# Weight transfers of 1 MB cut into four transfers of 32 partitions each, in an eight-core decoder layer

## The chip, the cores and the metric

The kernel runs as one program on the 8 cores of one Trainium2 chip. The metric is the device time in microseconds (us) of the slowest core, from the program's start to its end. Every core computes its own 32 of the 256 tokens and reads all the weights itself; the cores exchange nothing.

The engines of a core are named as in the profile: PE is TensorE (PEld its weight load), DVE is VectorE, ACT is ScalarE, POOL is GpSimd, SP is SyncE. SP computes nothing here: it issues transfers from HBM into the on-chip memory of 128 partitions, and waits until a buffer is free. Sixteen DMA engines carry the transfers of all issuers. A transfer from SP goes into queue q1 of the profile, one from POOL into q0, one from ACT into q10.

## The reference

One decoder layer over `x` of shape (1, 256, 1024), in float32:

```python
h = rms_norm(x, mix_norm_w)
proj = h @ w_in                       # 1024 x 5640: aq ak av mq mk mv mo mi mf ga gm
...
attn = moba_attention(qa, ka, va)     # 8 heads x 64, one block of 256: causal softmax attention
qk = silu(causal_depthwise_conv(concat([mq, mk]), conv_w, conv_b))
...                                   # mLSTM of 4 heads x 128 on qk, mv and the gates mi, mf
# both branches go through w_attn_branch / w_mlstm_branch, are gated by ga, gm and summed, then w_out
# peer_ffn: product keys choose 16 of 128*128 experts for each of 8 heads and each token
q = (hf @ w_query).reshape(T, PEER_HEADS, PEER_KEY_DIM)
s1 = einsum('thd,hnd->thn', q1, keys_1); s2 = einsum('thd,hnd->thn', q2, keys_2)
...                                   # top 16 of each, top 16 of the 256 sums, softmax -> expert, g
u = w_down[ec]
a = jax.nn.gelu(jnp.einsum('cd,chkd->chk', xc, u), approximate=False)
vv = w_up[ec]
return jnp.einsum('chk,chkd->cd', gc * a, vv)
```

What matters below: all dense weights together are 19 chunks of 2 MB, and after them each core fetches, for its 32 tokens and 8 heads, 16 experts each: 4096 rows of 8 KB, another 33.5 MB.

## The kernel before, in words

The weights stand in HBM as `weights[n, i]`, 19 chunks `n` of two halves `i`. A half is 128 rows of 2048 float32, 8 KB for each partition, 1 MB in all, one stretch of HBM. The buffer `ring` has room for 6 chunks (`RING = 6`, 16 KB per partition and chunk). Chunk `n` goes to place `n % 6`. The order is `CHUNKS`: mk, mq, mv, ak, aq, av, mo, ga, ga, gm, gm, wab, wmb, wo, wo and four of wq.

SP issues all weight transfers in a fixed order written out by hand (L268 to L286). In `chunk(n)` it waits first until the old content of the place has been used, which is until the two `wlo` subtractions of the chunk's last unit are done (mk, mv, ak, av: L260, L261) or until PE has gone through the chunk (`own_done`, L263). Then it issues two transfers (L265), one for each half. Each half has its semaphore, `raw<place>_<half>`, which rises by 16 when the transfer has landed. The first six chunks wait for nothing. After the first three of them come six small transfers (`gbias`, `con4`, `sel4`, `smask`, twice `angles`); the keys (`keysT`, 1 MB, L281) come ahead of the last two chunks.

Those who wait for a half are ACT, which rounds the mk, mv, ak and av weights to a high part (`whi`, L366 and L390), and PE, which multiplies the others directly (`own_chunk`, L915). A chunk of the first kind is two units of three products (L883, L885).

After the choice of experts, POOL issues 29 gathers of 1 MB (L348: 128 rows of 8 KB, one for each partition) and 9 gathers of pieces of the last three (L351). They go into the same ring buffer, which now counts as 12 slots of 1 MB, and are issued as slots come free. DVE makes the dot products of the down half (L847), ACT the gelu (L469), DVE a weighting matrix (L837), and PE the sum of the up half (L1117). The result leaves in two stores of 64 partitions, 64 KB each (L284, L473).

Of the kernel before, what the change touches and what calls it, by code (L numbers as in the profile page):

```python
# [54 lines left out]
UE = CE // 2  # L55
UNIT_COLS = UE // KD
BLOCKS = {_n: 2 if _n in BRANCH or _n == "mq" else 1 for _n, _ in OWN_ORDER}
RING = 6
# [24 lines left out]
PIECES = [("down", LAST + k, 0, D) for k in range(3)] + [("up", LAST + k, D, D) for k in range(2)]  # L83
PIECES += [("col%d" % j, GATHERS - 1, D + COLS * j, COLS) for j in range(GH)]
SPREADS = 3
FILL = {LAST - 3: (512,), LAST - 2: (512, 512), LAST - 1: (512,) * 5, LAST: (256,)}
GF = 32
GHALF = 64
# [9 lines left out]
def build(nc, a, out):  # L98
# [5 lines left out]
    def S(name):  # L104
        if name not in sems:
            sems[name] = keep.enter_context(nc.semaphore(name))
        return sems[name]

    def sb(name, shape, dt=f32):
        return keep.enter_context(nc.sbuf_tensor(name, shape, dt))  # L110
# [18 lines left out]
    with keep:  # L129
        ring = sb("ring", [128, RING, CE])  # L130
# [95 lines left out]
        last_rows = vmf[:, 482:482 + len(PIECES)].bitcast(u32)  # L226
        spread = vmf[:, 512:512 + SPREADS * OWN].rearrange("p (i t) -> p i t", i=SPREADS)

        def const(name):
            at, w = CON[name]  # L230
            return con[:, at:at + w]
# [4 lines left out]
        def bank(name):  # L236
            return misc[:, MISC[name] % 2, :]

        def own_place(o):  # L240
            return kv[:, 1, :] if o % 3 == 2 else own[:, o % 3, :]

        def raw_unit(u):
            n = INDEX[KV_ORDER[u // 2]]
            return ring[:, n % RING, UE * (u % 2):UE * (u % 2) + UE]
# [7 lines left out]
        @blk.sync  # L253
        def _(sp):
            def chunk(n):
                if n >= RING:
                    old = CHUNKS[n - RING]
                    if old[0] in KV:
                        u = 2 * KV_ORDER.index(old) + 2
                        sp.wait_ge(S("lo_dve"), u)  # L260
                        sp.wait_ge(S("lo_pool"), u)  # L261
                    else:
                        sp.wait_ge(S("own_done"), OWN_ORDER.index(old) + 1)  # L263
                for i in range(2):
                    sp.dma_start(ring[:, n % RING, UE * i:UE * i + UE], a["weights"][n, i]).then_inc(  # L265
                        S("raw%d_%d" % (n % RING, i)), 16)

            sp.dma_start(xT[:], a["xT"]).then_inc(S("x_loaded"), 16)  # L268
            for n in range(3):
                chunk(n)  # L270
            sp.dma_start(gbias[:], a["gbias"]).then_inc(S("gates_loaded"), 16)
            sp.dma_start(con4, a["con4"]).then_inc(S("gates_loaded"), 16)
            sp.dma_start(sel4, a["sel4"]).then_inc(S("gates_loaded"), 16)
            sp.dma_start(smask[0:OWN], a["smask"]).then_inc(S("con_loaded"), 16)
            sp.wait_ge(S("angles_blank"), 2)
            for i in range(2):
                sp.dma_start(angles[AD * i:AD * i + ROT], a["angles"]).then_inc(S("con_loaded"), 16)
            for n in range(3, len(CHUNKS)):
                if CHUNKS[n] == ("wq", 2):
                    sp.wait_ge(S("st_done"), 1)  # L280
                    sp.dma_start(mkbuf[:, 0:2 * PH * NK], a["keysT"]).then_inc(S("keys_loaded"), 16)  # L281
                chunk(n)
            sp.wait_ge(S("result0"), 1)
            sp.dma_start(out[0:64], result[0:64]).then_inc(S("stored0"), 16)  # L284
            sp.wait_ge(S("stored0"), 16)
            sp.wait_ge(S("stored1"), 16)  # L286
# [69 lines left out]
        def _(act):  # L356
# [6 lines left out]

            def hi(u):
                n = INDEX[KV_ORDER[u // 2]]
                act.wait_ge(S("raw%d_%d" % (n % RING, u % 2)), 16 * (n // RING + 1))  # L366
                if u >= 2:
                    act.wait_ge(S("unit_done"), u - 1)
                    act.wait_ge(S("lo_dve"), u - 1)
                    act.wait_ge(S("lo_pool"), u - 1)  # L370
                A(whi[:, u % 2, :], raw_unit(u), ACT.Copy).then_inc(S("w_hi"), 1)  # L371
# [15 lines left out]
                act.wait_ge(S("x_weighted"), k + 1)  # L387
                A(xhi[:, k, :], xw[:, k, :], ACT.Copy).then_inc(S("x_hi"), 1)

            act.wait_ge(S("raw0_0"), 16)  # L390
            for i in range(2):
                half = slice(UE // 2 * i, UE // 2 * i + UE // 2)
                A(whi[:, 0, half], raw_unit(0)[:, half], ACT.Copy).then_inc(S("w_hi0"), 1)
# [2 lines left out]
            act.wait_ge(S("x_loaded"), 16)  # L396
            A(scr[:], xTf, ACT.Square).then_inc(S("x_squared"), 1)
            hi(1)
            root("r", rcol[:], bank("r")[:, T:T + 2 * TT])
            root("r", rb[:], bank("r")[:, 0:T])  # L400
            hi(2)
            hi(3)
            to_turn("mq")
            hi(4)
# [72 lines left out]
        def _(dve):  # L477
# [353 lines left out]
            def weigh(i):  # L831

                grp, k = divmod(i, TOPK)
                dve.wait_ge(S("gelu"), i + 1)
                if i >= SPREADS:
                    dve.wait_ge(S("up_done"), i - SPREADS + 1)
                V.tensor_scalar(spread[:, i % SPREADS, :], const("sel"), acted[:, i:i + 1], g[:, grp, k:k + 1], ALU.mult, ALU.mult).then_inc(S("spread"), 1)  # L837

# [16 lines left out]
        def _(pe):  # L855
# [48 lines left out]
            def own_chunk(name, j=0):  # L904

                o, n = OWN_ORDER.index((name, j)), INDEX[name, j]
                if o == 2:
                    pe.wait_ge(S("kv_taken"), 7)
                if o >= 3:
                    pe.wait_ge(S("own_taken"), o - 2)  # L910
                slices = 4 if name in BRANCH else KD
                w = ring[:, n % RING, :].rearrange("p (k b j c) -> p k j b c", k=slices, j=GH, c=128)
                for k in range(slices):
                    if k % (slices // 2) == 0:
                        pe.wait_ge(S("raw%d_%d" % (n % RING, 2 * k // slices)), 16 * (n // RING + 1))  # L915
                    if name == "wab":
                        acts = [aT[:, k, :]]
                    elif name == "wmb":
                        acts = [hm[:, 1, OWN * k:OWN * k + OWN]]
                    elif name == "wo":  # L920
                        acts = [yT[:, 0, k, :]]
                    elif name == "wq":
                        acts = [h2[:, k, :]]
                    elif name == "mq":
                        acts = [hown[:, k, 0:OWN], hown[:, k, OWN:]]
                    else:
                        acts = [hown[:, k, OWN:]]
                    for i, x in enumerate(acts):
                        at = slice(128 * i, 128 * i + 128 * w.shape[3])
                        for t in range(GH):  # L930
                            last = mm(own_place(o)[OWN * t:OWN * t + OWN, at], x, w[:, k, t], start=k == 0 and i == 0, stop=k == slices - 1 and i == len(acts) - 1)  # L931
                last.then_inc(S("own_done"), 1)
# [30 lines left out]
            unit_low(1)  # L963
            pe.wait_ge(S("hown_ready"), 1)
            own_chunk("mq")
            unit(2)
            pe.wait_ge(S("ident_ready"), GH)
            turn("mq")
            for u in (3, 4, 5):
                unit(u)  # L970
            pe.wait_ge(S("gates_read"), 1)
            own_chunk("aq")

            pe.wait_ge(S("rotary_weighted"), 2)
# [15 lines left out]
            filled(mm(use("qss")[:, 0:PAIRS * OWN], headmean[:], qn[:, 1, :], start=True, stop=True))  # L990
            unit(7)
            own_chunk("mo")
            pe.wait_ge(S("q_normed"), 1)
            filled(mm(use("qrot")[:, 0:PAIRS * OWN], rot[:], qn[:, 0, :], start=True, stop=True))
# [14 lines left out]
            for i in range(2):  # L1009
                dst = use("S%d" % i)  # L1010
                rows = slice(AD * i, AD * i + AD)
# [39 lines left out]
            for h in range(AH):  # L1051
                i, j = h % 2, h // 2
# [53 lines left out]
            for i in range(GATHERS):  # L1106
# [6 lines left out]
                for j in range(GH):  # L1113
                    if i == GATHERS - 1:
                        pe.wait_ge(S("col%d_of%d" % (j, i)), 16)
                    at = D + COLS * j
                    last = mm(acc[OWN * j:OWN * j + OWN, :], spread[:, i % SPREADS, :], gring[:, slot, at:at + COLS], start=False, stop=i == GATHERS - 1)  # L1117
                    if i == GATHERS - 1 and j % 2:
                        last.then_inc(S("half_done"), 1)
                if i < GATHERS - 1:  # L1120
                    last.then_inc(S("up_done"), 1)
                for n in FILL.get(i, ()):
                    mm(bank("sc0")[:, 0:n], ident[:], xwf[:, 0:n], start=True, stop=True)  # L1123
# [78 lines left out]
```

## Time and profile before

| what | value |
|---|---|
| median of 3 runs | 238.33 us (238.2 to 238.62) |
| the profiled execution's own time | 238.17 us |
| span of its slowest core (core 6) | 236.3 us |
| spans of all cores | 233.9 to 236.3 us |
| PE busy | 152.4 us (64%) |
| DVE busy | 144.2 us (61%) |
| POOL busy | 78.6 us (33%) |
| ACT busy | 56.5 us (24%) |
| read from HBM by the core | 75.74 MB, 321 GB/s over the span |
| transfers from SP (q1) | 42.13 MB, 52.8% of the span of 16 DMA engines |
| gathers from POOL (q0) | 33.56 MB, 41.6% |

The span runs from the core's first to its last instruction. The share of a queue is the time that its packets took, added over the 16 DMA engines, over 16 times the span. A packet here is mostly one row of 8 KB. The landing time of a transfer runs from its issue to its semaphore, so it contains the time in which the transfer stood in the queue behind others.

### The profile page before, as it was taken

To read this page: it belongs to the slowest core of one execution; us is meant where nothing else is said; L and a number is where in the kernel's file an instruction comes from. 1 tells how busy PE (TensorE), PEld (TensorE's weight loads), DVE (VectorE), ACT (ScalarE), POOL (GpSimd) and SP (SyncE) were. 2 spreads that over 40 slices of the span, in tenths; PEclk is the share of its full clock that TensorE was granted. 3 is DMA by queue.
4 is the path that set the end of the run, shared out by engine and by line. 5 is a ranking of instruction groups with operands and counts; after the bars stand their busy time and mean duration, and the time that the engine had idled before them with its cause. 6 is when DMAs were issued, how large, how long until landed. Compare 5 with 4: busy or idle time off the path is not lost.

```text
span 236.3 us, 4525 instructions; the slowest of 8 cores (233.9 to 236.3 us)
## 1 busy us (share of the span) xinstructions
PE 152.4 (64%) x1866; PEld 103.1 (44%) x1866; DVE 144.2 (61%) x350; ACT 56.5 (24%) x109; POOL 78.6 (33%) x67
## 2 busy tenths in 40 slices
PE   0399999699999977977783530156533333323995
PEld 0079899599789866636572310011100000000231
DVE  1465699998579644412259369888756455555561
ACT  2390615409730322341012030311100000000010
POOL 2059533552710000000045760056854423760000
PEclk9999999889999999979999555555555555555699
DMA  5999999999999999999999999999999999999971
GB/s 143 305 330 329 337 331 347 345 345 343 347 340 345 341 337 320 322 340 327 343 338 326 347 322 344 352 331 347 337 341 344 329 331 337 344 344 336 330 265 32
DMA packets 11308, 76.17 MB, mean 322 GB/s; under 512 B 1360, under 2 KB 1648, under 8 KB 2456
## 3 DMA queue, kind: packets, MB, share of 16 engines
q1 hardware_dynamic: 5976, 42.13, 52.8%
q0 software_dynamic: 5088, 33.56, 41.6%
q10 hardware_dynamic: 224, 0.20, 0.6%
q8 instruction: 15, 0.25, 0.5%
q14 instruction: 5, 0.04, 0.1%
HBM read 75.74 MB, written 0.13 MB: 321 GB/s over the span
## 4 chain that ended last, share of the span: by engine, by line
DMA 38%; PE 34%; DVE 16%; issue 6%; POOL 4%; ACT 1%; POOLq 0%; SPq 0%; DVEq 0%; ACTq 0%
DMA ring<-in_experts,vm 23%; DMA ring<-in_weights 11%; PE kv L883 10%; PE kv L885 5%; PE own L931 4%; PE kv L931 4%; DMA pack<-in_pack 4%; DVE mkbuf L567 3%; DVE ring L847 3%; DVE wlo L485 2%; PE kv L1117 2%; PE own L950 2%; POOL ring L348 2%; POOL ring L351 2%; PE misc L977 1%
## 5 line engine op out<-in xcount | busy, mean ns | idle before, releaser
L1117 PE MATMUL kv<-ring,vm 128*32 128x256 f32 x256 | 33.5, 600 | 52.8 <-DVE vm L837 52.6
L847 DVE SCALAR_TENSOR_TENSOR ring<-ring,xT 128x1024 f32<-128x1024 f32 x32 | 39.1, 1222 | 20.9 <-DMA ring<-in_experts,vm 20.8
L348 POOL DMA_INDIRECT ring<-in_experts,vm x29 | 34.5, 1191 | 34.4 <-PE kv L1117 24.6
L1117 PEld LDWEIGHTS kv<-ring,vm 128*32 128x32 f32 x256 | 7.5, 136 | 79.5 <-issue 77.6
L298 POOL TENSOR_TENSOR wlo<-ring,whi 128x704 fp32r<-128x704 f32 x8 | 16.9, 2108 | 29.2 <-ACT whi L371 16.3
L469 ACT ACTIVATE vm<-vm 128x1 f32<-128x1 f32 x32 | 6.5, 203 | 72.8 <-DVE ring L847 72.8
L334 POOL TENSOR_TENSOR xT<-hbuf,rb 128x256 f32<-128x256 f32 x4 | 2.8, 726 | 52.9 <-DVEq L742 52.9
L931 PE MATMUL own<-ring,hbuf 128*32 128x128 f32 x512 | 16.4, 274 | 4.2 <-issue 3.1
L485 DVE TENSOR_TENSOR wlo<-ring,whi 128x1344 fp32r<-128x1344 f32 x8 | 16.1, 2015 | 4.1 <-ACT whi L371 3.5
L837 DVE TENSOR_SCALAR vm<-pack,vm 128x32 f32<-128x32 f32 x32 | 13.2, 414 | 8.7 <-ACT vm L469 8.7
L931 PEld LDWEIGHTS own<-ring,hbuf 128*32 128x32 f32 x512 | 13.8, 110 | 7.1 <-issue 4.9
L371 ACT ACTIVATE whi<-ring 128x2048 fp32r<-128x2048 f32 x7 | 13.4, 1911 | 10.1 <-PE kv L885 5.6
L351 POOL DMA_INDIRECT ring<-in_experts,vm x9 | 10.6, 1180 | 10.3 <-PE kv L1117 7.9
L931 PE MATMUL kv<-ring,hbuf 128*32 128x128 f32 x256 | 9.4, 296 | 5.5 <-DMA ring<-in_weights 5.2
L883 PE MATMUL kv<-xhi,whi 128*128 128x256 f32 x64 | 10.2, 307 | 2.3 <-DVE vm L514 2.3
L950 PE MATMUL own<-xw,pack 128*4 128x256 f32 x32 | 4.5, 625 | 9.6 <-DVE xw L525 9.6
L883 PEld LDWEIGHTS kv<-xhi,whi 128*128 128x128 f32 x64 | 9.2, 213 | 3.4 <-DVE vm L514 2.5
L931 PEld LDWEIGHTS kv<-ring,hbuf 128*32 128x32 f32 x256 | 7.7, 117 | 6.5 <-issue 3.2
L883 PE MATMUL kv<-xlo,whi 128*128 128x256 f32 x64 | 9.6, 296 | 0.0
L1123 PE MATMUL misc<-xw,ident 128*128 128x512 f32 (+1 forms) x18 | 9.3, 647 | 0.0
L885 PE MATMUL kv<-whi,xhi 128*128 128x256 f32 x64 | 9.3, 288 | 0.0
L885 PE MATMUL kv<-whi,xlo 128*128 128x256 f32 x64 | 9.0, 283 | 0.0
(228 smaller groups left out, 257.3 us busy)
## 6 DMA issues: line engine op xcount, KB each, us to landing
ring<-in_weights SPq DMA_DIRECT2D x38, 1024.0 KB, 20.1
xT<-in_xT SPq DMA_DIRECT2D x1, 1024.0 KB, 8.2
mkbuf<-in_keysT SPq DMA_DIRECT2D x1, 1024.0 KB, 22.8
ring<-in_experts,vm POOLq DMA_INDIRECT x38, 25.6
pack<-in_pack ACTq DMA_DIRECT2D x1, 127.0 KB, 8.3
angles<-in_angles SPq DMA_DIRECT2D x2, 32.0 KB, 21.0
out<-nat SPq DMA_DIRECT2D x1, 64.0 KB, 2.0
out<-nat ACTq DMA_DIRECT2D x1, 64.0 KB, 2.0
```

What stands on the lines that cost most here:

```text
L298: P.tensor_tensor(wlo[:, u % 2, 0:POOL_LO], raw_unit(u)[:, 0:POOL_LO], whi[:, u % 2, 0:POOL_LO].bitcast(f32), ALU.subtract).then_inc(S("lo ...
L348: P.indirect_dma_start(gring[:, slot, :], None, a["experts"], bass.IndirectOffsetOnAxis(ap=expert[:, grp, k:k + 1], axis=0)).then_inc(S("r ...
L351: P.indirect_dma_start(gring[:, (i + EXPERT_SLOT0) % GRING, at:at + n], None, a["experts"].rearrange("n (b d) -> (n b) d", d=n), bass.Indi ...
L371: A(whi[:, u % 2, :], raw_unit(u), ACT.Copy).then_inc(S("w_hi"), 1)
L485: V.tensor_tensor(wlo[:, u % 2, POOL_LO:], raw_unit(u)[:, POOL_LO:], whi[:, u % 2, POOL_LO:].bitcast(f32), ALU.subtract).then_inc(S("lo_dv ...
L837: V.tensor_scalar(spread[:, i % SPREADS, :], const("sel"), acted[:, i:i + 1], g[:, grp, k:k + 1], ALU.mult, ALU.mult).then_inc(S("spread"), 1)
L847: V.scalar_tensor_tensor(out=down, in0=down, scalar=1.0, in1=xrep, op0=ALU.mult, op1=ALU.mult, accum_out=dots[:, i:i + 1]).then_inc(S("dot ...
L883: last = mm(dst, w[:, k, at], x[:, k, :], **f)
L885: last = mm(dst, x[:, k, at], w[:, k, :], **f)
L931: last = mm(own_place(o)[OWN * t:OWN * t + OWN, at], x, w[:, k, t], start=k == 0 and i == 0, stop=k == slices - 1 and i == len(acts) - 1)
L1117: last = mm(acc[OWN * j:OWN * j + OWN, :], spread[:, i % SPREADS, :], gring[:, slot, at:at + COLS], start=False, stop=i == GATHERS - 1)
L1123: mm(bank("sc0")[:, 0:n], ident[:], xwf[:, 0:n], start=True, stop=True)
```

## The change

Each of the two transfers of a chunk is issued as four, one for each 32 partitions (0 to 31, 32 to 63, 64 to 95, 96 to 127), of 256 KB each. All four raise the semaphore of their half by 16, so those who wait for the half wait for 64 in place of 16, and for a multiple of 64 at later rounds of the ring. Order, places, bytes and buffers are the same. The transfers of `xT`, `keysT`, the small tables, the gathers and the stores stay as they are.

```diff
+QUARTERS = 4
+RAW = 16 * QUARTERS
...
                 for i in range(2):
-                    sp.dma_start(ring[:, n % RING, UE * i:UE * i + UE], a["weights"][n, i]).then_inc(
-                        S("raw%d_%d" % (n % RING, i)), 16)
+                    for q in range(QUARTERS):
+                        rows = slice(32 * q, 32 * q + 32)
+                        sp.dma_start(ring[rows, n % RING, UE * i:UE * i + UE], a["weights"][n, i][rows]).then_inc(
+                            S("raw%d_%d" % (n % RING, i)), 16)
...
-                act.wait_ge(S("raw%d_%d" % (n % RING, u % 2)), 16 * (n // RING + 1))
+                act.wait_ge(S("raw%d_%d" % (n % RING, u % 2)), RAW * (n // RING + 1))
...
-            act.wait_ge(S("raw0_0"), 16)
+            act.wait_ge(S("raw0_0"), RAW)
...
-                        pe.wait_ge(S("raw%d_%d" % (n % RING, 2 * k // slices)), 16 * (n // RING + 1))
+                        pe.wait_ge(S("raw%d_%d" % (n % RING, 2 * k // slices)), RAW * (n // RING + 1))
```

The start of SP's row before, with what each transfer writes and its size in partitions and elements:

```order
L268 DMA xT<-in_xT 128x2048
L265 DMA ring<-in_weights 128x2048 x6
L271 DMA gbias<-in_gbias 4x2
L272 DMA yT<-in_con 4x512
L273 DMA gate<-in_sel 4x512
L274 DMA smask<-in_smask 32x256
```

The same place after; the line numbers are four higher.

```order
L272 DMA xT<-in_xT 128x2048
L269 DMA ring<-in_weights 32x2048 x24
L275 DMA gbias<-in_gbias 4x2
L276 DMA yT<-in_con 4x512
L277 DMA gate<-in_sel 4x512
L278 DMA smask<-in_smask 32x256
```

Six issues ahead of the small transfers have become 24. The other place is the end of SP's row, where the last chunk waits for its buffer; before:

```order
L265 DMA ring<-in_weights 128x2048 [waits own_done]
L265 DMA ring<-in_weights 128x2048
L284 DMA out<-nat 64x256 [waits result0]
```

And after:

```order
L269 DMA ring<-in_weights 32x2048 [waits own_done]
L269 DMA ring<-in_weights 32x2048 x7
L288 DMA out<-nat 64x256 [waits result0]
```

The wait stands ahead of the same chunk, and eight issues follow it in place of two.

## Rows read from the trace of the kernel before

**Rows 1.** The page, span in 40 slices: busy tenths of DMA engines, GB/s moved

```profile
DMA  5999999999999999999999999999999999999971
GB/s 143 305 330 329 337 331 347 345 345 343 347 340 345 341 337 320 322 340 327 343 338 326 347 322 344 352 331 347 337 341 344 329 331 337 344 344 336 330 265 32
```

**Rows 2.** Busy time by stretch: us, engines with (x instructions), PEclk, DMA share, GB/s

```profile
20.00:36.00 16.00, 15.53 (x225) 15.09 (x224) 11.46 (x20) 4.74 (x5) 8.62 (x6) 1.00 0.98 333
36.00:53.00 17.00, 14.66 (x111) 14.46 (x110) 16.09 (x35) 6.40 (x6) 8.16 (x4) 0.90 0.99 346
60.00:80.00 20.00, 20.00 (x249) 17.56 (x245) 15.46 (x27) 7.11 (x12) 5.44 (x2) 1.00 1.00 344
100.00:115.00 15.00, 11.03 (x207) 6.93 (x210) 3.99 (x13) 3.66 (x9) 0.00 (x0) 0.89 1.00 336
150.00:200.00 50.00, 21.61 (x160) 4.62 (x161) 33.75 (x65) 5.34 (x22) 24.36 (x18) 0.50 0.99 338
200.00:230.00 30.00, 17.55 (x88) 4.96 (x88) 16.94 (x31) 2.03 (x10) 9.36 (x8) 0.62 0.96 327
```

**Rows 3.** The chain that ended last: start us, us, what

```profile
106.31 0.33 SPq L265
106.64 0.04 issue
106.68 27.13 DMA ring<-in_weights
133.81 0.04 issue
133.85 1.93 PE kv L931 x32
...
203.47 26.61 DMA ring<-in_experts,vm
```

**Rows 4.** Who waited for whom, SP's queue: us in total, times, longest us

```profile
SPq L265 <- PE own L931: 26.7, 6, 6.7
SPq L261 <- POOL wlo L298: 22.8, 3, 16.4
SPq L265 <- PE kv L931: 18.3, 3, 12.6
```

**Rows 5.** The page, DMA queues: packets, MB, share of 16 engines

```profile
q1 hardware_dynamic: 5976, 42.13, 52.8%
q0 software_dynamic: 5088, 33.56, 41.6%
```

**Rows 6.** DMA in 233 to 236.3 us, the two stores: 40 slices, packets, queues

```profile
DMA  0000000000000000479720002488510000000000
GB/s 0 0 0 0 0 0 0 0 0 0 0 0 0 0 0 25 124 186 211 186 63 0 0 0 74 124 223 199 137 38 0 0 0 0 0 0 0 0 0 0
DMA packets 160, 0.13 MB, mean 40 GB/s; under 512 B 32, under 2 KB 160, under 8 KB 160
q10 hardware_dynamic: 80, 0.07, 8.0%
q1 hardware_dynamic: 80, 0.07, 8.0%
```

**Rows 7.** DMA packets in 25.2:25.8, in 25.8:28.4 and in 28.4:29 us

```profile
DMA packets 29, 0.24 MB, mean 396 GB/s; under 512 B 0, under 2 KB 0, under 8 KB 0
...
DMA packets 235, 0.79 MB, mean 306 GB/s; under 512 B 80, under 2 KB 112, under 8 KB 152
...
DMA packets 30, 0.25 MB, mean 410 GB/s; under 512 B 0, under 2 KB 0, under 8 KB 0
```

**Rows 8.** Issues by line: duration ns min/median/max; of L265 also landing

```profile
L265 SPq DMA_DIRECT2D ring<-in_weights x38: 327/528/3997, 1.2 to 106.7; - x38
DMA to landing us min/median/max: 10.3/20.1/32.4
...
L274 SPq DMA_DIRECT2D smask<-in_smask x1: 316/316/316, 6.9 to 6.9; - x1
```

**Rows 9.** SP's and POOL's timeline: start us, us, what, x count

```profile
1.19 4.33 SPq L265 DMA_DIRECT2D ring<-in_weights  x6
...
126.33 1.12 POOL L348 DMA_INDIRECT ring<-in_experts,vm  x1 [4.53 <-DVE vm L763]
```

## The prediction

> **What bounds the kernel now.** I read the span in slices first [rows 1]. From the second slice to the 38th the DMA engines are busy nine tenths or more in every slice, and they move 305 to 352 GB/s throughout. No other engine does that: PE has long weak stretches and DVE too. The stretches [rows 2] say it with two more digits: the DMA share is 0.98 to 1.00 both where weights come (20 to 115 us) and where experts come (150 to 200 us), at 333 to 346 GB/s. The last stretch, 200 to 230 us, has 0.96. The kernel is bound by the bytes that its DMA engines carry, and there is no stretch in which a later transfer could make up for an earlier one.
>
> The chain that ended last [rows 3] names many other things up to 106 us, PE and DVE above all, and this could mislead. SP does wait for buffers, 26.7, 22.8 and 18.3 us behind three kinds of users [rows 4], but it waits with a long queue in front of it: a weight transfer lands 10.3 us after its issue at the least, 20.1 us in the median [rows 8]. The queue never ran empty. From 106.68 us the chain is itself a transfer in the queue, 27.13 us long, and near the end again one of the gathers, 26.61 us. So what the weights take longer in the DMA engines, the end comes later, one to one; and a compute engine that waits longer for weights costs nothing more.
>
> **The present price of a transfer.** SP's queue took 52.8% of the 236.3 us for 42.13 MB [rows 5]: 124.8 us, or 2.96 us per MB. A weight transfer is 1.049 million bytes, so 3.11 us, which is 337 GB/s. There are 38 of them: 118 us.
>
> **Part 1, the four issues.** SP makes 152 weight issues in place of 38, 114 more. One costs 327 ns at the least and 528 in the median, the first six cost 4.33 us, 0.72 each, and the 32-partition transfer of smask cost 316 ns [rows 8, 9]. Issues of 3 to 4 us are those in which the queue is full. Four issues cost 1.3 us by the shortest, 2.9 us by the first six; both are below the 3.11 us in which the DMA engines work off their bytes. SP stays ahead. I take 0, from 0 to 4 us (the first eight issues of chunk 0, and the same behind the last wait for a buffer, up to 8 x 0.4 us). Behind these issues stand the small tables, whose issue moves from 5.6 us to some 8 to 18 us; they come to the front of the queue at 25.8 us only [rows 7], so they stay hidden. The gathers are issued by POOL and don't pass SP.
>
> **Part 2, more completions.** Each transfer ends with a small packet on each of the 16 engines, 114 x 16 = 1824 more. The stores show an upper price: 160 packets, of which 128 are of 1 KB, took 16.0% of 3.3 us on 16 engines, 53 ns each [rows 6]. 1824 of these over 16 engines are 6 us. The lower bound is 0. A completion carries next to nothing, so I take 1 us.
>
> **Part 3, the partitions that a transfer reaches.** Before, every transfer reaches all 128 partitions at a time. After, two quarters in a row reach only the lower 64, and the next two only the upper 64. The trace of before has no large transfer of this kind. The nearest rows are the two stores of 64 partitions at the end [rows 6]: in the slice in which the first kept the engines nine tenths busy it moved 211 GB/s, and the second peaked at 223, with nothing beside them, against 337 for the transfers over 128. Their rows are of 1 KB and go the other way, so a part of the loss may be the size; it is still the only row that shows fewer partitions. I take 211 GB/s as the rate when all engines stand in the same half: 1.049/211 = 4.97 us for a transfer, 1.86 more than now.
>
> The Trainium skill, in "SBUF — State Buffer", section "Door 1: The DMA port swizzle (why `[64,N]` ≈ `[32,N]`)", says that a transfer reaches only those of 16 memory ports that its partitions belong to: partitions 0 to 31 and 32 to 63 belong to the same eight, and it gives 189 GB/s for 32 partitions against 328 for 128, at 1 MB. The stores agree in sense, with 211 GB/s. By the page's ratio a transfer would take 3.11 x 328/189 = 5.40 us, and the 38 together 87 us more, an estimate that I don't put into the sum.
>
> But the engines need not stand in the same half. Each has its own queue and runs on without the others. Rows 7 show how far apart they are: the small tables, which were issued directly behind one another, come up between 25.8 and 28.4 us, and none before or after. 2.6 us of spread against 3.11 us for a whole transfer: the engines are strewn over nearly all of it. Then one that works on the lower half meets the others there about half of the time. I take half of each transfer at the 211 GB/s rate. For the other half there are two bounds: today's rate, 3.11 us, or what the engines reach at their best in a short stretch, 410 GB/s [rows 7], 2.56 us, since HBM has less to give at the same time.
> - free half at 3.11: (4.97 + 3.11)/2 = 4.04 us, 0.93 more, times 38: 35 us
> - free half at 2.56: (4.97 + 2.56)/2 = 3.77 us, 0.66 more, times 38: 25 us
>
> I take the middle, 30 us. The outer bounds of this part are a gain of 3 us (every transfer at the best long stretch, 346 GB/s [rows 2], 3.03 us: 38 x 0.08) and 71 us (38 x 1.86).
>
> **The sum.** The profiled execution took 238.17 us, of which 236.3 are the span; the median of the runs is 238.33, 0.1% above. 238.2 + 30 + 1 + 0 = 269 us.
>
> **Rivals.**
> - All together: the engines stay close enough to one another that nearly all of a transfer runs at 211 GB/s: 238.2 + 71 = 309 us. For it: two engines that share a way slow each other by the same amount and so don't drift apart there, and a buffer is only handed on when the slowest has finished. Against it: the spread of rows 7. The Trainium skill, on the page and in the section named above, stands for this one, with 325 us by its figures.
> - Only the small costs: the 64-partition rate of the stores is due to their 1 KB rows or to the direction, and what remains is part 2 and some of part 1, or a slight crowding: 2 to 10 us, 244 us. For it: weight rows stay 8 KB.
> - Nothing: the bytes and the HBM are what binds at 337 GB/s, small packets go into gaps, SP is ahead. 238.2 us. Against it: this needs the reach in partitions to cost nothing although half of the destinations are left out at a time.
> - The other side, faster: engines now read a quarter of 256 KB, a short stretch of HBM, together, in place of rows spread over 1 MB. If this lifts the weight phase from 337 to the 346 GB/s of the best stretch, it brings 3 us: 235 us. It decides only if the partitions cost less than 3 us. For it speaks that the rate in the weight phase changes from 333 to 346 among stretches with the same kind of transfers [rows 2], so the order of reads may matter. Against it: the gathers, with rows strewn over all of HBM, reach 338, the same rate.
>
> **How the numbers follow.** The forecast 0.55 (its own range 255 to 290), all together 0.12, small costs 0.15, nothing 0.10, faster 0.08. The range runs from 238 to 296 us: it leaves out the faster case and the far one, 0.2 together. Two runs of this kernel can be told apart at about 0.2%: faster 0.08, same 0.10, slower 0.82.
>
> **What the profile of the changed kernel would show.** SP's queue: 42.13 MB again, and 58% of a span of 267 us (155 us) for the forecast; 53% would be no change, and about 64% all together. The slices of the weight phase: 260 to 285 GB/s with the DMA share still at 0.95 or more (210 all together, 337 none), while the gathers keep 330 to 340. The first gather is issued at about 155 us in place of 126.33 [rows 9], and from there to the end it is as long as before. Packets of q1 rise by 1824. The median issue of SP is near 0.33 us outside the full queue; if it is above 0.75 us, part 1 is wrong and SP binds. Small tables that land after 35 us, with DVE waiting for them, would be a cost that I left out. PE and ACT wait more for weights, SP less for buffers. Wrong I am above all if the weight phase keeps its 337 GB/s: then the reach in partitions is no limit at this load.

## The result

| | before | after |
|---|---|---|
| median of 10 runs | 238.58 us (237.85 to 239.17) | 296.12 us (293.23 to 297.97) |
| ratio after to before | | 1.239 (95% interval 1.2353 to 1.2427) |
| profiled execution | 238.17 us | 297.64 us |
| span of its slowest core | 236.3 us | 295.8 us |

The ratio compares the fast runs of both kernels, so it lies a little below 296.12 over 238.58.

The change costs 57.5 us. The forecast was 269 us, 31 more than before, with a range of 238 to 296. The sign was right, the loss about half of what came, and the measured time stands at the upper end of the range.

The page of the changed kernel, as [rows 1] and [rows 5] of before: the slices of the DMA engines and what they moved, and the two large queues (packets, MB, share of 16 engines).

```profile
DMA  6999999999999999999999999999999999999993
GB/s 161 214 229 219 221 216 222 224 225 226 224 227 225 228 228 229 229 229 233 236 234 231 199 225 244 256 309 345 342 336 346 338 346 337 347 349 337 330 299 109
q1 hardware_dynamic: 7800, 42.13, 63.6%
q0 software_dynamic: 5088, 33.56, 33.5%
```

The reader should see two kernels in one. From the second slice to the 24th (slices are 7.4 us now) the engines are as busy as before and move 214 to 236 GB/s, but for one of 199, in place of 305 to 352. Then gathers mix in and the rate climbs. From the 28th slice on only gathers are left, and it is 330 to 349 again, as before, until the last two slices. The gathers' own price has not changed: 33.5% of 295.8 us is 99.1 us, before it was 41.6% of 236.3, 98.3 us. The weights' queue went from 124.8 to 188.1 us.

Three stretches of the changed kernel, in the columns of [rows 2], two with weights and one with gathers:

```profile
36.00:53.00 17.00, 13.68 (x98) 13.30 (x98) 13.42 (x25) 5.79 (x5) 7.81 (x3) 0.90 1.03 221
80.00:115.00 35.00, 30.23 (x418) 26.46 (x411) 16.84 (x38) 6.42 (x15) 0.00 (x0) 0.76 1.02 228
210.00:260.00 50.00, 21.62 (x160) 4.59 (x160) 36.34 (x89) 5.85 (x24) 23.63 (x18) 0.50 0.99 342
```

At 226 GB/s, the middle of the weight phase, a transfer of 1.049 million bytes takes 4.64 us in place of 3.11; 38 times 1.53 us is 58 us, the whole loss. The timeline of POOL has nearly the same at one point, the first gather, at 126.33 us in [rows 9] and 55 us later now:

```profile
181.53 1.12 POOL L352 DMA_INDIRECT ring<-in_experts,vm  x1 [14.91 <-DVE vm L767]
```

SP's side: its issues, with their duration (ns, min/median/max), and the time from issue to landing; then two of those who waited in the changed kernel (us in total, times, longest).

```profile
L269 SPq DMA_DIRECT2D ring<-in_weights x152: 348/1076/3842, 1.2 to 157.8; - x152
...
DMA to landing us min/median/max: 13.4/32.0/36.4
```

```profile
PE own L935 <- DMA ring<-in_weights: 25.7, 12, 3.7
...
SPq L269 <- PE own L935: 0.8, 1, 0.8
```

The median issue takes 1.08 us, and the chain that ended last gives SP 25% of the span. That looks as if issuing were the bound. It is not: the landing time of 32 us says that some 7 MB stand in the queue, so SP is held by the full queue, and the run e4 below has as many issues at a median of 0.58 us and no loss. The waits have changed sides: PE now waits 25.7 us for weights at this line alone, and SP 0.8 us for buffers behind PE at this line, where it had waited 26.7 us [rows 4].

### The profile page after: what moved, and what is told of

It reads as the page before. It is cut to its first block, busy times and chain, and to the rows that moved or that the text cites. A ratio compares the mean times of both kernels' runs of the same rounds, so it can differ in the third digit from the quotient of the medians.

```text
span 295.8 us, 4639 instructions; the slowest of 8 cores (290.7 to 295.8 us)
## 1 busy us (share of the span) xinstructions
PE 175.9 (59%) x1866; PEld 119.3 (40%) x1866; DVE 143.0 (48%) x350; ACT 56.7 (19%) x109; POOL 80.2 (27%) x67
## 3 DMA queue, kind: packets, MB, share of 16 engines
q0 software_dynamic: 5088, 33.56, 33.5%
## 4 chain that ended last, share of the span: by engine, by line
DMA 39%; SPq 25%; PE 15%; DVE 11%; issue 4%; POOL 3%; ACT 1%; POOLq 0%; DVEq 0%
SPq L269 25%; DMA ring<-in_weights 22%; DMA ring<-in_experts,vm 17%; PE kv L887 4%; PE kv L889 4%; DVE mkbuf L571 2%; DVE ring L851 2%; PE kv L1121 2%; POOL ring L352 1%; PE kv L935 1%; PE own L935 1%; POOL ring L355 1%; DVE ident L553 1%; ACT whi L375 1%; PE misc L981 1%
## 5 line engine op out<-in xcount | busy, mean ns | idle before, releaser
L302 POOL TENSOR_TENSOR wlo<-ring,whi 128x704 fp32r<-128x704 f32 x8 | 19.1, 2382 | 34.5 <-ACT whi L375 18.3
L935 PE MATMUL own<-ring,hbuf 128*32 128x128 f32 x512 | 19.1, 303 | 12.5 <-DMA ring<-in_weights 12.4
L935 PE MATMUL kv<-ring,hbuf 128*32 128x128 f32 x256 | 14.1, 365 | 15.1 <-DMA ring<-in_weights 14.1
L935 PEld LDWEIGHTS own<-ring,hbuf 128*32 128x32 f32 x512 | 15.5, 121 | 15.3 <-DMA ring<-in_weights 11.2
L489 DVE TENSOR_TENSOR wlo<-ring,whi 128x1344 fp32r<-128x1344 f32 x8 | 14.6, 1825 | 13.7 <-ACT whi L375 9.7
L935 PEld LDWEIGHTS kv<-ring,hbuf 128*32 128x32 f32 x256 | 10.0, 145 | 18.4 <-DMA ring<-in_weights 11.0
L887 PE MATMUL kv<-xhi,whi 128*128 128x256 f32 x64 | 11.6, 336 | 6.5 <-DVE vm L518 3.5
L887 PEld LDWEIGHTS kv<-xhi,whi 128*128 128x128 f32 x64 | 10.5, 241 | 7.6 <-issue 3.9
L384 ACT ACTIVATE nat<-own 128x128 f32<-128x128 f32 (+1 forms) x10 | 2.9, 293 | 53.4 <-PE own L935 41.4
L935 PE MATMUL own<-ring,yT 128*32 128x128 f32 x128 | 7.7, 420 | 8.1 <-DMA ring<-in_weights 8.1
```

Source lines behind the costliest of these rows:

```text
L302: P.tensor_tensor(wlo[:, u % 2, 0:POOL_LO], raw_unit(u)[:, 0:POOL_LO], whi[:, u % 2, 0:POOL_LO].bitcast(f32), ALU.subtract).then_inc(S("lo ...
L489: V.tensor_tensor(wlo[:, u % 2, POOL_LO:], raw_unit(u)[:, POOL_LO:], whi[:, u % 2, POOL_LO:].bitcast(f32), ALU.subtract).then_inc(S("lo_dv ...
L887: last = mm(dst, w[:, k, at], x[:, k, :], **f)
```

## The experiments

All edits are shown against the changed kernel, unless said otherwise. The theories are A, the reach: what a transfer costs depends on which partitions it covers; B, a price for each transfer (issue, completion, two rows for each of the 16 engines); C, which rows of HBM are read together. Stretches and pages are those of the slowest core.

**e1: two transfers of 64 partitions**

```diff
-QUARTERS = 4
+QUARTERS = 2
-                        rows = slice(32 * q, 32 * q + 32)
+                        rows = slice(64 * q, 64 * q + 64)
```

> Each 1 MB transfer as two of 64 partitions, 512 KB each, which is half as many transfers as in the change. Theory A (the reach in partitions: a transfer over partitions 0 to 63 gets through the same half of the ways into the memory as one over 0 to 31): about the same as the change, 285 to 300 us, weight phase 215 to 240 GB/s. Theory B (a price for each transfer, its completion and its two rows per engine): a third of the change's 114 extra transfers, so 238.5 + 57.5/3 = about 258 us, weight phase near 290 GB/s. Theory C (which rows of HBM are read together) makes it lie between, 260 to 290 us.

Measured: 295.95 us, ratio 1.2355 (1.2166 to 1.2544). A third of the extra transfers (38 in place of 114), all of the loss: B falls. The stretch from 36 to 53 us, 220 GB/s:

```profile
36.00:53.00 17.00, 12.20 (x91) 11.80 (x90) 13.75 (x27) 6.74 (x6) 6.71 (x4) 0.90 1.01 220
```

**e2: four transfers of all partitions, a quarter of the columns each**

```diff
-                        rows = slice(32 * q, 32 * q + 32)
-                        sp.dma_start(ring[rows, n % RING, UE * i:UE * i + UE], a["weights"][n, i][rows])...
+                        at = slice(UE // 4 * q, UE // 4 * q + UE // 4)
+                        sp.dma_start(ring[:, n % RING, UE * i:UE * i + UE][:, at], a["weights"][n, i][:, at])...
```

> Each 1 MB transfer as four of 256 KB over all 128 partitions, rows of 2 KB in place of 8 KB: as many transfers and completions as in the change. Theory A (reach in partitions): near the kernel before, 238 to 245 us, 325 GB/s or more in the weight phase. Theory B (price for each transfer): as slow as the change, 290 us or more.

Measured: 255.02 us, ratio 1.0714 (1.0614 to 1.0813), between the two theories, so neither expectation was met. The queue on its page shows what else changed: the rows are of 2 KB, and there are 22392 packets in place of 7800.

```profile
q1 hardware_dynamic: 22392, 42.13, 54.6%
```

and its stretch from 36 to 53 us:

```profile
36.00:53.00 17.00, 13.37 (x99) 13.16 (x99) 16.06 (x41) 6.37 (x5) 5.60 (x3) 0.90 0.97 293
```

Here 8 rows in place of 2 go to each engine in a transfer, so this run mixed two things and says little on B by itself. It does say that rows of 2 KB and the fourfold number of transfers cost 17 us together here, less than a third of the loss of the change.

**e3: the same destinations, other rows of HBM**

```diff
-                        sp.dma_start(ring[rows, n % RING, UE * i:UE * i + UE], a["weights"][n, i][rows])...
+                        sp.dma_start(ring[rows, n % RING, UE * i:UE * i + UE], a["weights"][n, i][q:128:4])...
```

with the rows stored in that order in HBM, so that every partition gets what it had.

> The change, but with the rows of the weights stored in another order in HBM, so that the 32 rows of a transfer are every fourth row of the 1 MB and not one stretch of 256 KB; destinations as in the change. Theory A (reach in partitions on the receiving side): no difference to the change, 296 us. Theory C (which rows of HBM are read together): back to 238 to 250 us.

Measured: 294.44 us, ratio 1.2369 (1.22 to 1.2539). No difference to the change is seen: C falls.

**e4: four transfers of every fourth partition**

```diff
-                        rows = slice(32 * q, 32 * q + 32)
+                        rows = slice(q, 128, 4)
```

> Four transfers of 32 partitions, but of every fourth partition (q, q+4, q+8 ...), read from every fourth row: each transfer spans all 128 partitions. Theory A: much of the loss comes back, 240 to 265 us, since both halves of the partitions are reached by each transfer. Theory B (price for each transfer, two rows for each engine): as slow as the change, 296 us.

Measured: 239.83 us, ratio 1.0054 (1.002 to 1.0088). The stretch from 36 to 53 us, the queue of the page, and SP's issues:

```profile
36.00:53.00 17.00, 14.36 (x120) 14.16 (x119) 16.09 (x34) 8.73 (x7) 8.80 (x5) 1.00 1.01 347
```

```profile
q1 hardware_dynamic: 7800, 42.13, 53.1%
```

```profile
L269 SPq DMA_DIRECT2D ring<-in_weights x152: 468/583/2258, 1.2 to 116.5; - x152
```

This is the run that settles the cause. As many transfers, issues, packets, bytes and rows for each engine as in the change, 32 partitions in each, and it runs at 347 GB/s where the change has 221. What differs is which 32 partitions a transfer covers, and with them which rows of HBM it reads, which e3 has shown to cost nothing. It also gives the price of parts 1 and 2 of the prediction together: 0.54% (0.2 to 0.88), 1.3 us for 114 more transfers.

Runs e1 (295.95 us, as slow as the change) and e4 (239.83 us, next to no loss) agree. The page's 189 GB/s against 328, for transfers of 1 MB, is a ratio of 0.58. Here, with a queue that is kept full, it was 226 against 337, 0.67, and for this kernel the measured one holds.

**e5: the quarters in the order 0, 2, 1, 3**

```diff
-                    for q in range(QUARTERS):
+                    for q in (0, 2, 1, 3):
```

> The change with the quarters issued in the order 0, 2, 1, 3, so that every engine changes between the lower and the upper 64 partitions after two rows in place of four. Lockstep (the engines that share a way are always at the same row, so they always meet): no difference, 285 to 300 us, 220 to 235 GB/s in the weight phase. Strewn (they drift and meet by chance): the meeting is shorter and drift counts for more, 250 to 280 us.

Measured: 283.5 us, ratio 1.1877 (1.1729 to 1.2024), in the gap between the two ranges. The cores show what the time of the slowest hides. The same program, in the same execution: core 6 first, core 1 behind it (60 to 80, 80 to 100, 100 to 120 us).

```profile
60.00:80.00 20.00, 20.00 (x212) 17.95 (x211) 13.10 (x23) 12.12 (x15) 8.79 (x4) 1.00 1.02 273
80.00:100.00 20.00, 18.64 (x342) 16.52 (x340) 11.97 (x27) 4.06 (x12) 0.00 (x0) 0.91 1.02 297
100.00:120.00 20.00, 15.03 (x254) 10.24 (x253) 6.75 (x17) 6.56 (x13) 0.00 (x0) 0.91 1.02 356
```

```profile
60.00:80.00 20.00, 20.00 (x212) 17.95 (x211) 15.16 (x24) 12.05 (x15) 9.90 (x5) 1.00 1.02 240
80.00:100.00 20.00, 17.57 (x284) 15.72 (x282) 11.76 (x25) 3.81 (x11) 0.00 (x0) 0.91 1.02 238
100.00:120.00 20.00, 13.49 (x221) 10.42 (x221) 7.11 (x18) 4.70 (x9) 0.00 (x0) 0.84 1.02 242
```

Core 6 climbs out of the slow rate altogether and spans 255.4 us, core 1 stays near it and spans 283.1. So the slow rate is no fixed property of such a transfer: it depends on something that differs between cores and moves in time. Where the engines of a core stand to one another is the likely thing, as the queue of both cores holds the same transfers, but this is argued. What the other cores load beside it changes too, and no run holds it still.

**e6: eight transfers of 16 partitions, in order**

```diff
-QUARTERS = 4
+QUARTERS = 8
-                        rows = slice(32 * q, 32 * q + 32)
+                        rows = slice(16 * q, 16 * q + 16)
```

> Each 1 MB transfer as eight of 16 partitions, 128 KB each, in order, one row for each engine. Theory A with lockstep: 16 partitions have half the ways of 32, so about 113 GB/s, 9.3 us for 1 MB in place of 4.6: 238.5 + 38 x 6.2 = 470 us. If only the half of the partitions mattered, or if the engines were strewn: 296 us or little more. Theory B (price for each transfer, 266 extra): 238.5 + 57.5 x 266/114 = 373 us.

Measured: 327.09 us, ratio 1.3703 (1.3626 to 1.3779). None of the three numbers. The slices of its page (8.2 us each):

```profile
GB/s 164 138 132 142 133 141 154 163 174 180 179 185 183 193 199 218 215 199 202 200 205 207 207 203 212 207 249 273 318 371 345 344 336 341 341 425 423 423 391 35
```

It moves 132 to 142 GB/s up to 49 us, not far above the 113 (half of 226) on which the expectation for engines in step was built, and reaches 199 at about 120 us. As in e5 the rate climbs slowly. That the engines are together at first and slowly strewn would look like this, but where they stand is not seen.

**e7: the 16-partition pieces by turns in the lower and the upper half** (against e6)

```diff
-                    for q in range(QUARTERS):
+                    for q in (0, 4, 1, 5, 2, 6, 3, 7):
```

> As the one before, but the pieces of 16 partitions are issued in the order 0, 4, 1, 5, 2, 6, 3, 7, so that successive rows of an engine go to the lower and the upper half in turn. Full lockstep: the same as in order, near 470 us. If engines get out of step by a row or more, much faster than in order, 250 to 320 us.

Measured: 309.68 us (303.13 and 316.22), too far apart for an interval, and somewhat less slow than e6. Like e6, it rules out full lockstep over the whole phase (470 us), and it is inside what was given for engines out of step.

**e8: lower half from SP, upper half from ACT, for the first three chunks** (against e1)

```diff
+            for n in range(3):
+                for i in range(2):
+                    act.dma_start(ring[64:128, n, UE * i:UE * i + UE], a["weights"][n, i][64:128])...
...
-                    for q in range(QUARTERS):
+                    for q in range(1 if n < 3 else QUARTERS):
```

> For the first three chunks (6 MB) only, SP issues the lower 64 partitions of each 1 MB and ACT the upper 64, on its own queue; all later weights go in two transfers of 64 partitions from SP. Read is the rate between 10 and 25 us. If each engine serves the two queues by turns, row by row, both halves of the memory are in use and the rate rises above the 220 GB/s of the rest, to 250 to 330 GB/s; with engines in lockstep row by row it stays at 220. The time of the whole kernel stays near 290 us, since 32 of 38 transfers are as in the run with two transfers of 64 partitions.

Measured: 291.74 us, ratio 1.2222 (1.2097 to 1.2346). From 10 to 22 us, with half of the bytes on each queue, the rate is 248 GB/s, in e1 it is 223 (packets, MB, mean of that window on the slowest core of each, e8 first and e1 behind it):

```profile
DMA packets 459, 2.97 MB, mean 248 GB/s; under 512 B 96, under 2 KB 96, under 8 KB 96
```

```profile
DMA packets 413, 2.68 MB, mean 223 GB/s; under 512 B 86, under 2 KB 86, under 8 KB 86
```

That is 11% more on this core, just short of the 250 that was expected. Over the eight cores it is 248 to 283 GB/s, 263 in the mean, against 220 to 241 and 228 in e1: 15% more, inside the expectation on seven of eight, and still far from the 337 of whole transfers. The Trainium skill, "SBUF — State Buffer", section "Can I just issue two DMAs to hit both halves?", gives 6% for two concurrent transfers, one on each half, over a single one. This run had 15% over cores (11% on the slowest), so it agrees that the second half is not won, and puts the gain higher.

**e9 and e10: eight engines four rows, and eight rows, behind** (against e1)

```diff
+            for r in range(4):          # 8 in e10
+                sp.dma_start(ring[r // 4:32:4, 4 + (r & 3) // 2, UE * (r & 1):UE * (r & 1) + UE],
+                             a["weights"][0, 0][r // 4:32:4])...
...
```

SP waits for these extra transfers before it issues chunk 4, whose place they write to.

> Two transfers of 64 partitions for each 1 MB, as in the run of 292 to 296 us, but right behind xT come four extra transfers of 8 rows of 8 KB, which by their shape run on the first 8 of the 16 engines only. So these engines are four rows behind the other eight for the rest of the queue, which is half a period: when one eight writes to partitions 0 to 63, the other should write to 64 to 127. Theory Step (engines that share a way hold each other in step, so that they always meet; once apart they stay apart): the rate rises to 300 GB/s or more and the time falls to 240 to 260 us, although 0.26 MB more is moved. Theory Fixed (a transfer of 64 partitions costs its rate whatever the other engines do): 296 us.

> The same with eight extra transfers in place of four: the first 8 engines are eight rows behind, a whole period of lower and upper half, so that they meet the others again on the same half. Theory Step: 285 to 297 us, 220 to 240 GB/s. Theory Fixed: 296 us. If it is as fast as with four, an offset of any size is enough, and the meeting by rows is the wrong picture.

Measured: 301.31 us for four (ratio 1.2667, 1.2577 to 1.2757) and 299.52 for eight (1.2591, 1.2555 to 1.2628). The offset of half a period brought nothing: both times are near the 296 us of theory Fixed, though e5 has shown that the rate is not fixed. Theory Step in the form "these eight meet the other eight, and once apart they stay apart" falls. Either the pairs that meet are others than the offset parts, or the engines fall back into step, or the offset never came about, as no view shows which engine carries a row. The rate within e9 looks like this: 60 to 64 us in 40 slices of 0.1 us, first e9, then the kernel before.

```profile
GB/s 82 82 328 0 410 410 82 82 328 82 410 410 82 328 0 410 410 82 82 328 0 328 492 82 82 328 0 328 492 82 82 246 82 410 410 164 246 82 246 492
```

```profile
GB/s 573 164 492 328 82 655 82 246 737 328 82 410 328 164 246 410 328 328 328 164 328 246 410 246 328 492 246 246 573 328 246 492 328 246 492 492 328 492 410 328
```

In e9 the same pattern (82, 82, 328, 0, 410, 410) comes back every 0.5 to 0.6 us, in slightly changing form, and before no such beat is to be seen. It shows that all rows take nearly the same time, so that the engines keep their places for several rows. It doesn't show that they hold one another there.

**e11: only the first 1 MB of each chunk is cut**

```diff
-                    for q in range(QUARTERS):
+                    for q in range(QUARTERS if i == 0 else 1):
+                        rows = slice(32 * q, 32 * q + 32) if i == 0 else slice(0, 128)
...
```

> Only the first 1 MB of each chunk is cut into four transfers of 32 partitions, the second stays one of 128: 19 of the 38. If the price belongs to each cut transfer (1.53 us more for each): 238.5 + 19 x 1.53 = 268 us. If the whole transfers in between take the engines out of step, and the cut ones then meet by chance: 248 to 260 us.

Measured: 300.78 us (296.87 and 304.69). Half of the transfers whole again, and nothing is won. Even the faster of the two runs is 29 us above the higher of the numbers expected, so the picture of a price that belongs to each cut transfer is wrong too. Its slices, 7.4 us each:

```profile
GB/s 171 204 242 227 224 212 202 211 198 200 207 231 220 243 239 237 243 237 237 234 231 229 258 250 242 318 340 338 334 333 350 351 344 349 348 346 339 308 267 36
```

**e12: only the first six chunks are cut**

```diff
-                    for q in range(QUARTERS):
+                    for q in range(QUARTERS if n < RING else 1):
+                        rows = slice(32 * q, 32 * q + 32) if n < RING else slice(0, 128)
...
```

> Only the first six chunks (the first 12 MB of weights) are cut into four transfers of 32 partitions, all later ones are whole. Theory Recover (the slow rate ends with the last cut transfer, the price belongs to the stretch in which they are in the queue): 12 x 1.53 = 18 us more, 257 us, with 225 GB/s up to about 55 us and 335 to 345 GB/s from there on. Theory Persist (once the engines are in step, whole transfers stay slow too, as the run with every second transfer cut suggests): 285 us or more, and 220 to 245 GB/s up to the end of the weights.

Measured: 256.23 us, ratio 1.072 (1.0689 to 1.0752); 257 was expected by Recover. The slices of its page, 6.4 us each, and its stretches:

```profile
GB/s 168 219 226 227 227 211 228 227 226 227 316 344 330 334 348 330 352 335 352 333 347 348 348 326 300 331 344 335 349 329 339 351 333 351 349 343 344 306 309 46
```

```profile
36.00:53.00 17.00, 13.68 (x98) 13.31 (x98) 13.89 (x26) 5.58 (x5) 7.81 (x3) 0.90 1.01 223
53.00:60.00 7.00, 4.04 (x19) 4.04 (x20) 6.33 (x18) 2.99 (x3) 2.97 (x1) 0.65 1.03 229
60.00:80.00 20.00, 20.00 (x200) 18.53 (x203) 12.99 (x21) 11.36 (x14) 11.79 (x5) 0.95 1.01 307
100.00:115.00 15.00, 11.52 (x191) 8.06 (x190) 5.92 (x15) 6.62 (x13) 0.00 (x0) 1.00 0.99 345
```

The slow rate ends within one slice, at 64 us (the stretch from 60 to 80 mixes both rates). Up to there the slices add up to 13.9 MB, which is xT, the small tables and the six cut chunks: it ends with the last cut transfer in the queue. 17.2 us for 12 transfers of 1 MB is 1.44 each. Together with e11: the price belongs to a stretch of the queue that holds cut transfers, and whole ones that stand between them pay it too.

## Why the prediction was right in sign and too small

**What bounds the kernel.** Held. The DMA share was 0.98 to 1.03 in every stretch from 12 to 285 us, no engine hid any of the loss, and 38 times the extra time for one transfer is the loss of the whole kernel.

**Parts 1 and 2, issues and completions.** Taken as 0 and 1 us; e4 measured 1.3 us for both. The small tables moved to 14 to 16 us in SP's row and came to the front of the queue at about 34 us. `smask` landed at 36.9 us, later than the 35 that I had named as a sign of a cost left out, but nothing waited for it. The median issue did exceed the 0.75 us that I had named as the sign of SP as the bound. The sign was badly chosen, as a full queue lengthens issues as well; landing times or e4 tell the two apart.

**Part 3, the rate in one half.** The rate of the stores, 211 GB/s, was a fair bound, a little too low: the weight phase ran at 214 to 236 but for one slice.

**Part 3, the step that failed: "about half of the time".** This is the term that was mis-sized. I took half of each transfer at 4.97 us and the rest at 2.56 to 3.11, 3.9 us in the middle, 0.79 us more than now. Measured are 4.64 us, 1.53 more, much nearer to the 1.86 of the rival "all together". SP's queue took 188 us of the engines' time, where 155 stood for the forecast and 64% of 307 us, 196, for that rival. The forecast case had a range of its own, 255 to 290 us, and the measured time lies outside it. That it is at the edge of the whole range is owed to that range's width, not to this step. The reason I gave was the spread of the small tables over 2.6 us [rows 7]. That spread is still there. Computed from the packet records of the traces, for `smask`, 32 rows of 1 KB, on each of the 8 cores:

```
                     first to last row reached, us      one row of 1 KB, ns (10% / median / 90%)
kernel before        1.9 to 3.0                         46 /  46 /  57
e4, every fourth     1.5 to 3.0                         46 /  46 / 162
the change           2.3 to 4.6                         68 /  83 / 102
e1, halves of 64     2.0 to 4.4                         68 /  82 / 101
```

The weight rows of 8 KB say it more sharply. From 36 to 100 us, on all 8 cores, three of four took less than 400 ns before, with a median of 309. In the change the median of 14002 rows is 585 ns, nearly twice that, and the shortest took 468. If each engine met others half of the time, about half of these rows would have been fast. None was.

So the engines are strewn over a good part of a transfer in all four, and nevertheless every weight row of the change is slow, and the very same small rows take 83 ns in place of 46. Being strewn as a group does not keep the engines from getting into each other's way. Chance was the wrong model. What stands in its place is argued: engines that slow each other would be coupled and keep their places, which fits the rate that climbs only over tens of microseconds, and differently on each core (e5, e6). I had written the argument for it myself, in the rival (those who share slow each other by the same amount, so they don't drift apart), and gave it 0.12.

**What stays open.** That the choice of partitions of a transfer is the cause is shown (e1, e3, e4), and that the slow rate is not a fixed property of such a transfer too (the two cores of e5). That it is the half of the partitions that counts fits e1 and e4, but no run has spread a transfer within one half. That the places of the engines to one another set the rate is argued, and which engines would hold which in step is open: the only attempt, e9 against e10, found no difference. Nor is it shown why whole transfers between cut ones are slow as well (e11), while whole ones behind the last cut one are not (e12). A reading that fits is that an engine in a whole transfer meets others that are in a cut one, as all are strewn over more than a transfer; this is argued only, no run isolates it.

## What to carry to other kernels

Where the DMA engines are the bound, look at which partitions a transfer reaches before its size: 256 KB over every fourth partition cost 0.5% here, 512 KB over a contiguous half cost 24%. If a load must be cut, cut it so that each piece spans all 128 partitions with long rows, and don't count on neighbouring pieces to fill the other half, on one queue or on two. And where several engines share one resource, don't multiply its price by a chance of meeting: bound it by always meeting (309 us here, against 296 measured), and take that end unless something keeps them apart.

## What the runs showed of the hardware

- Contiguous 32 or 64 partitions: about 226 GB/s in place of 337 for loads that keep the queue full (the change, e1), and 8 KB rows of 585 ns in place of 309 in the median. Every fourth partition, 32 in all: no such loss (e4). Contiguous 16: 132 to 142 GB/s up to 49 us, 199 to 218 from 114 us (e6).
- Cutting every second transfer of 1 MB (e11) slowed all of them; cutting the first 12 (e12) slowed only those.
- The slow rate can dissolve by itself: 242 GB/s on one core and 356 on another of the same execution, after 100 us of the same queue (e5).
- Rows of 2 KB in place of 8 KB, over all partitions and in four times as many transfers, cost 7% of the kernel's time (e2), at 293 GB/s from 36 to 53 us.
